# Eight of 22 split projection units computed model tile by model tile beside the first modulation product

## The chip, the cores and the metric

The kernel runs as one program on the 8 cores of one Trainium2 chip. Each core owns 64 of the 512 latent tokens, and reads all weights for itself. The metric is the device time of the slowest core in microseconds (us), as a median of several executions. On each core five engines work side by side: TensorE (PE in the profile, PEld for its weight loads), VectorE (DVE), ScalarE (ACT), GpSimd (POOL, here mostly an issuer of DMAs) and SyncE (SP, an issuer of DMAs). They wait for each other by semaphores, and each engine does its instructions strictly in the order in which they are written. The die of cores 0 to 3 and the die of cores 4 to 7 are told apart in the profile.

## The reference

One layer of a diffusion trunk with 512 latent tokens and 256 context tokens of width 2048. What matters here is its beginning:

```
mod   = silu(c) @ w_ada + b_ada           # 6 x 2048 columns: shift, scale, gate, and again for the MLP
h     = x   * (1 + mod[1])   + mod[0]     # latent tokens, modulated
hc    = ctx * (1 + mod_c[1]) + mod_c[0]   # context tokens, with mod_c from c_ctx and the same weights
z, zc = h @ w_in, hc @ w_in               # q (512 columns), kv (256), rotary key (64), u (1024), v, o (1024), gates (16)
...
c_kv  = rms_norm(z_kv)                    # keys and values of the attention
u     = silu(dwconv_centred(z_u))         # queries and keys of the mLSTM
...                                       # both mixers, w_out, layer norm, gated MLP, layer norm
```

The first two of the six parts of `mod` are needed before anything of `h` exists. The other four parts (columns 4096 on, called ada25 here) are needed later.

## The kernel before

**Names.** P is 128, a model tile is 128 of the 2048 rows that a product sums over, so there are KT = 16 of them. A token axis of 768 is held as 256 context and 512 latent tokens. `ps` is PSUM with its eight banks of 512 columns. "Split" means that a number is held as a rounded part (`_hi`) and the remainder (`_lo`), and that a product takes three passes: hi x hi, lo x hi and hi x lo.

**The first modulation product.** `w_ada`'s first 4096 columns come in as `wada`: eight column steps j of 512 columns, each in four transfers s of 1 MB (a transfer holds 4 model tiles). SP issues them in order, and each waits for the slot's last use (`ada_used`). After transfer s of step j the tensor engine does four products of 32 weight columns side by side in the array; I call this a modulation group, and there are 32. At the end of step j ScalarE copies the result to `mrows` and `turn_rows` turns it into columns. After every second step (q = j // 2) four model tiles of `h` can be made: VectorE makes `modT`, scales its own tokens' `h_own`, and VectorE and ScalarE make `hT_hi` and `hT_lo` from `xT` (`h_mod`, `h_hi`, `h_lo`). `xT` comes in four transfers of 1.5 MB, one after every second step.

**The projection units.** Every column of `w_in` that all tokens need, and those that only the own tokens need, come in as 56 units of 0.5 MB (`z_w`), through three `raw` slots, in the order of the table `UNITS`:

- 22 split units: `krg` (rotary key and gates), `kv` 0 and 1, `u` 0 to 7, two halves each. Such a unit is 128 columns and 8 model tiles; ScalarE rounds it (`hi_part`, writes `w_hi`), VectorE takes the remainder (`lo_part`, writes `w_lo`), and the tensor engine does 24 pairs of a product of 256 and one of 512 columns (`split_unit`, L1472 and L1473).
- 34 units for the 66 own tokens alone: 8 `q`, 16 `o`, 4 `nope`, 4 `rope`, 2 `uk`, a few products each.

The tensor engine starts them after the whole modulation product: first the eight `q` units, then split units and own units by turns. After both halves of a `u` chunk VectorE convolves it over the tokens (`convolve`, L1113 to L1119). After the `kv` chunks their squares are summed on the tensor engine, and VectorE scales them (`norm`, L1100).

**The rest of the modulation** runs on VectorE: 96 chunks of 0.5 MB (`dve_w`, five slots, issued by POOL's `fetch` at L609) are added up one after another into `dve_acc` (`add_ada`, L1088 and L1091). The table `DVE_ADA` says after which unit's place how many of the 96 additions stand on VectorE. After every 16 the tensor engine sums the rows over the partitions (`sum_dve`, L1546).

**What sets the order.** The tables `UNITS`, `SPLIT_AHEAD` (at whose place the hi and lo part of a split unit are made) and `DVE_ADA`, and the queues: on VectorE an addition that waits for its transfer holds up the `lo_part` behind it, and a `convolve` waits for the tensor engine; on SP a `fetch` waits until the slot's unit of three before is used up; on POOL every fetch waits for the additions before it.

**Behind the units** come attention, the mLSTM, the output projection and the MLP, whose weights (`stream`, 148 units of 1 MB) pass through a ring of slots. The change does not touch them.

## Time and profile before

| | |
|---|---|
| median of 3 runs | 1131.04 us (1130.19 to 1138.43) |
| the profiled execution's own time | 1138.73 us |
| span of its slowest core (7) | 1137.1 us |
| PE, DVE, ACT, POOL busy on it | 932.0, 629.2, 366.9, 230.8 us |
| PE weight loads | 572.2 us |
| moved by DMA | 315.71 MB, mean 278 GB/s |

Read it by stage and not as a whole: no engine and no queue is busy all the time, and the limit changes several times. The profiled execution is 7.7 us over the median; 1.6 us of its time lie outside the span. "Granted clock" is the share of the full 2.4 GHz that the tensor engine was given in a stretch; 0.50 is 1.2 GHz.

### The profile page before, as it was taken

Reading aid. Unit: us, or ns where it says so; the run is one execution under the profiler, and the core shown is the slowest. Engines: PE = TensorE matmul, PEld = TensorE weight load, DVE = VectorE, ACT = ScalarE, POOL = GpSimd, SP = SyncE. Lnnn points to the kernel's source line nnn. Section 1 sums busy time; section 2 is a strip of 40 time slices with the busy share of each in tenths; the row PEclk is TensorE's granted clock in tenths of the full one; section 3 lists DMA queues with packets and bytes.
Section 4 is the critical chain, followed back from the end, with each engine's and each line's share of the span. In section 5 each row is a group of like instructions: output and inputs, shape, how many; then the busy total and the mean of one; then the engine's idle time right before and its main releaser. Section 6 shows DMA issues by size and latency. Waiting matters only on the chain.

```text
span 1137.1 us, 12522 instructions; the slowest of 8 cores (1108.1 to 1137.1 us)
## 1 busy us (share of the span) xinstructions
PE 932.0 (82%) x4292; PEld 572.2 (50%) x4292; DVE 629.2 (55%) x616; ACT 366.9 (32%) x383; POOL 230.8 (20%) x217
## 2 busy tenths in 40 slices
PE   2656759999899999979998878698899988876765
PEld 0111218666568988356687544455555555522211
DVE  0022446678746556576764786877887787700003
ACT  0022411133112111322232443357776667500000
POOL 0000022111211111021000090424445544410000
PEclk9955579998788889987899899689999999999998
DMA  8999799766966764985359896379999999999993
GB/s 262 342 337 339 277 301 302 256 215 197 312 246 233 257 228 159 325 290 195 108 170 321 255 316 239 146 250 341 348 339 337 328 346 345 346 333 346 346 336 138
DMA packets 60413, 315.71 MB, mean 278 GB/s; under 512 B 7217, under 2 KB 7865, under 8 KB 36015
## 3 DMA queue, kind: packets, MB, share of 16 engines
q1 hardware_dynamic: 41919, 247.79, 64.4%
q0 software_dynamic: 18432, 67.12, 17.5%
q8 instruction: 36, 0.59, 0.2%
q14 instruction: 26, 0.21, 0.1%
HBM read 314.26 MB, written 0.57 MB: 277 GB/s over the span
## 4 chain that ended last, share of the span: by engine, by line
PE 51%; DMA 29%; DVE 10%; issue 4%; ACT 3%; POOL 2%; SPq 0%; DVEq 0%; POOLq 0%; ACTq 0%
DMA ring<-stream 13%; PE ps L1819 13%; PE ps L1473 10%; DMA wada<-ada 10%; DVE ring_lo L1310 5%; PE ps L1472 5%; PE ps L1489 2%; DMA wv<-w_v 2%; ACT s_hi L897 2%; DMA raw<-z_w 2%; PE ps L1803 2%; PE ps L1546 1%; PE ps L1923 1%; PE ps L1448 1%; PE ps L1650 1%
## 5 line engine op out<-in xcount | busy, mean ns | idle before, releaser
L1310 DVE TENSOR_TENSOR ring_lo<-ring,s_hi 128x2048 fp32r<-128x2048 f32 (+1 forms) x107 | 258.1, 2440 | 66.4 <-ACT s_hi L897 66.4
L897 ACT ACTIVATE s_hi<-ring 128x2048 fp32r<-128x2048 f32 (+1 forms) x107 | 197.8, 1862 | 87.4 <-PE ps L1819 67.9
L1819 PE MATMUL ps<-s_hi,x_st 128*128 128x512 f32 (+1 forms) x352 | 143.7, 414 | 32.9 <-DVE ring_lo L1310 32.5
L1819 PE MATMUL ps<-ring_lo,x_st 128*64 128x512 f32 (+1 forms) x352 | 138.8, 405 | 0.0
L609 POOL DMA_DIRECT2D dve_w<-ada x96 | 51.0, 531 | 393.0 <-DVE dve_acc L1091 240.1
L1091 DVE SCALAR_TENSOR_TENSOR dve_acc<-dve_w,cT_s,dve_acc 128x1024 f32<-128x1024 f32 x90 | 115.4, 1282 | 27.2 <-DMA dve_w<-ada 22.2
L1923 PE MATMUL ps<-ring,h_all 128*64 128x512 f32 x352 | 84.1, 601 | 38.4 <-DMA ring<-stream 37.3
L1448 PE MATMUL ps<-wada,cpad 128*32 128x512 f32 x256 | 60.0, 1027 | 60.6 <-DMA wada<-ada 60.6
L1819 PEld LDWEIGHTS ps<-s_hi,x_st 128*128 128x128 f32 (+1 forms) x352 | 59.1, 168 | 80.4 <-issue 54.0
L703 ACT ACTIVATE w_hi<-raw 128x1024 fp32r<-128x1024 f32 x22 | 23.3, 1058 | 184.3 <-DMA raw<-z_w 184.3
L1356 DVE TENSOR_TENSOR down_sb<-ps,gate 128x512 f32<-128x512 f32 x2 | 1.4, 692 | 131.5 <-PE ps L1923 131.5
L1473 PE MATMUL ps<-hT_lo,w_hi 128*128 128x512 f32 x176 | 73.8, 419 | 0.0
L1473 PE MATMUL ps<-hT_hi,w_hi 128*128 128x512 f32 x176 | 73.8, 419 | 0.0
L1473 PE MATMUL ps<-hT_hi,w_lo 128*128 128x512 f32 x176 | 73.7, 419 | 0.0
L1923 PEld LDWEIGHTS ps<-ring,h_all 128*64 128x64 f32 x352 | 24.8, 136 | 95.4 <-issue 95.3
L1819 PE MATMUL ps<-s_hi,x_lo 128*66 128x512 f32 x176 | 71.4, 406 | 0.0
L1472 PE MATMUL ps<-hT_hi,w_hi 128*128 128x256 f32 x176 | 56.3, 320 | 9.7 <-DVE w_lo L1000 9.6
L1000 DVE TENSOR_TENSOR w_lo<-raw,w_hi 128x1024 fp32r<-128x1024 f32 x22 | 26.9, 1223 | 64.8 <-ACT w_hi L703 64.5
L1819 PEld LDWEIGHTS ps<-ring_lo,x_st 128*64 128x64 f32 (+1 forms) x352 | 49.2, 140 | 25.0 <-issue 1.8
L1021 DVE TENSOR_TENSOR modT<-ps,vecs 128x4 f32<-128x4 f32 x8 | 1.2, 157 | 107.4 <-PE ps L1435 107.4
L1489 PE MATMUL ps<-raw,h_own 128*66 128x512 f32 x96 | 52.7, 692 | 7.9 <-DMA raw<-z_w 6.1
L1448 PEld LDWEIGHTS ps<-wada,cpad 128*32 128x32 f32 x256 | 7.2, 138 | 102.5 <-issue 102.3
(268 smaller groups left out, 1605.8 us busy)
## 6 DMA issues: line engine op xcount, KB each, us to landing
ring<-stream SPq DMA_DIRECT2D x148, 1024.0 KB, 17.6
dve_w<-ada POOLq DMA_DIRECT2D x96, 512.0 KB, 6.1
wada<-ada SPq DMA_DIRECT2D x32, 1024.0 KB, 13.5
raw<-z_w SPq DMA_DIRECT2D x56, 512.0 KB, 6.7
late_w<-ada POOLq DMA_DIRECT2D x32, 512.0 KB, 5.8
wv<-w_v SPq DMA_DIRECT2D x16, 512.0 KB, 5.5
xT_s<-xT SPq DMA_DIRECT2D x4, 1536.0 KB, 15.0
xnat_s<-xnat SPq DMA_DIRECT2D x16, 384.0 KB, 8.5
```

The costliest lines, as they stand in the source:

```text
L609: pool.dma_start(dve_w[m % ADA_SLOTS][:], io["ada25"][i, k]).then_inc(dve_w_in[m % ADA_SLOTS], 16)
L703: nc.scalar.activation(w_hi[:, s % 2, :], raw[:, n % RAWS, :], ACT.Copy).then_inc(hi_ready, 1)
L897: nc.scalar.activation(s_hi[:, n % HI, cols], ring[SLOT_OF[n]][:, cols], ACT.Copy).then_inc(s_hi_ready, 1)
L1000: nc.vector.tensor_tensor(w_lo[:, s % 2, :], raw[:, n % RAWS, :], w_hi[:, s % 2, :].bitcast(F32), ALU.subtract).then_inc(lo_ready, 1)
L1091: nc.vector.scalar_tensor_tensor(acc[:], w[:], cT[:, k:k + 1], acc[:], ALU.mult, ALU.add)\
L1310: nc.vector.tensor_tensor(ring_lo[SLOT_OF[n]][:, cols], ring[SLOT_OF[n]][:, cols], s_hi[:, n % HI, cols].bitcast(F32), ALU.subtract).then_ ...
L1448: mm = nc.tensor.matmul(ps[32 * k:32 * k + 32, j % 2, :], cpad[:, 4 * s + k, :], wada[:, s, k, :], start=(s == 0), stop=(s == 3))
L1472: nc.tensor.matmul(ps[:, 2 + x % 2, 0:CTX], lhs, hh[:, kt, 0:CTX], start=first, stop=last)
L1473: mm = nc.tensor.matmul(ps[:, x % 2, :], lhs, hh[:, kt, CTX:TOK], start=first, stop=last)
L1489: mm = nc.tensor.matmul(ps[0:NT, bank, :], h_own[:, flat(kt, NT)], raw[:, n % RAWS, e * 512:(e + 1) * 512], start=(kt == 0), stop=(kt == K ...
L1819: mm = nc.tensor.matmul(dst[0:rows, :], lhs, w[:, cols], start=first and p == 0, stop=last and p == len(stationary) - 1)
L1923: mm = nc.tensor.matmul(ps[r * OWN:(r + 1) * OWN, c, :], h_all[:, f, :], ring[SLOT_OF[n]][:, cols], start=(f == 0), stop=(f == FC - 1))
```

## The change

Eight of the 22 split units (`krg`, `kv` 0, `kv` 1 and `u` 0, two halves each) get another shape and place. The four 128-column chunks are cut by model tile instead: an `early` unit (q, p) holds the four model tiles 4q to 4q + 3 of two chunks (p = 0: `krg` and `kv` 0; p = 1: `kv` 1 and `u` 0). It is as large as a split unit and has as many products. All four chunks are open at once, in banks 0 to 5; the modulation groups use bank 6 alone and the turned rows bank 7.

- An early unit is done in four parts of 12 products, one model tile each (`early_part`). From modulation group 10 on one part stands behind each group, so parts 0 to 21 stand inside the modulation product; parts 22 and 23 follow it, then two `q` units, then the last two early units (their `h` tiles come last), then the other six `q` units.
- `turn_rows(j)` follows step j at once (before, it stood one step later). `mrows` has two rows of slots for eight.
- SP fetches raw units 0 to 6 between the `wada` transfers (`FETCH_BESIDE`). `hi_part` and `lo_part` of the early units stand between the pieces of `h` on ScalarE and VectorE.
- The first `dve_w` transfer needs no wait and starts with the kernel; transfers 1 and 2 wait for the end of the modulation product as before; from transfer 3 on POOL waits for the scaled `kv` (`normed`), because the squares and roots of `kv` now lie where `dve_w` 3 and 4 do.
- `DVE_ADA` gives the additions by weights. Three stand ahead of the first `u` unit, 93 behind it. Before, 39 stood ahead of `u` 1.
- The sum over the squares of `kv`, the swap of the rotary key, the steps on the gates and the bias additions are put to other units.

```diff
+CHUNKS = [("krg", 0), ("kv", 0), ("kv", 1), ("u", 0)]
+QUAD = 4
...
+UNITS = [("early", q, p) for q in range(3) for p in range(2)] + [("q", 0, 0), ("q", 0, 1), ("early", 3, 0), ("early", 3, 1)]
+UNITS += [("q", c, h) for c in range(1, QK) for h in range(2)]
...
+FETCH_BESIDE = {1: [0, 1], 2: [2], 3: [3], 4: [4], 5: [5], 6: [6]}
...
+EARLY_FROM = 4 * 2 + 2
...
-    for _ in range(1 if UNITS[_n] in HEAVY else 2):
-        DVE_ADA.setdefault(_n, []).append(divmod(_m, KT))
-        _m += 1
+    _to = round(IN_STREAM * KT * sum(_weight[:_n + 1]) / sum(_weight))
+    for _x in range(_m, _to):
+        DVE_ADA.setdefault(_n, []).append(divmod(_x, KT))
+    _m = _to
...
             def fetch(m):
 
                 i, k = divmod(m, KT)
-                if m == 0:
+                if m == 1:
                     pool.wait_ge(ada_used, 32)
                 elif m == 3:
-                    pool.wait_ge(h_lo_ready, KT)
+                    pool.wait_ge(normed, 2)
...
+            def early_part(g):
+
+                q, p, e = g // (2 * QUAD), g // QUAD % 2, g % QUAD
+                s = split_index(UNITS.index(("early", q, p)))
+                kt = QUAD * q + e
+                pe.wait_ge(lo_ready, s + 1)
+                pe.wait_ge(h_lo_ready, kt + 1)
+                for i in range(2):
+                    for r, (lhs, hh) in enumerate(passes3(s, (2 * e + i) * P)):
+                        first, last = kt == 0 and r == 0, kt == KT - 1 and r == 2
+                        nc.tensor.matmul(ps[:, 4 + p, i * CTX:(i + 1) * CTX], lhs, hh[:, kt, 0:CTX], start=first and i == 0,
+                                         stop=last, skip_group_check=True)
+                        mm = nc.tensor.matmul(ps[:, 2 * p + i, :], lhs, hh[:, kt, CTX:TOK], start=first, stop=last)
+                if e == QUAD - 1:
+                    mm.then_inc(split_done, 1)
...
             pe.wait_ge(act_own, 2)
             for j in range(8):
-                if j >= 2:
-                    pe.wait_ge(rows_kept, j - 1)
                 for s in range(4):
                     pe.wait_ge(ada_in[s], 16 * (j + 1))
                     for k in range(4):
-                        mm = nc.tensor.matmul(ps[32 * k:32 * k + 32, j % 2, :], cpad[:, 4 * s + k, :], wada[:, s, k, :],
+                        mm = nc.tensor.matmul(ps[32 * k:32 * k + 32, 6, :], cpad[:, 4 * s + k, :], wada[:, s, k, :],
                                               start=(s == 0), stop=(s == 3))
                     mm.then_inc(ada_used, 1)
-                if j:
-                    turn_rows(j - 1)
-            turn_rows(7)
+                    g = 4 * j + s - EARLY_FROM
+                    if g >= 0:
+                        early_part(g)
+                turn_rows(j)
+            for g in range(32 - EARLY_FROM, 3 * 2 * QUAD):
+                early_part(g)
```

**The tensor engine inside the modulation product**, third column step, before. A modulation group is a row and the row "x3" under it:

```order
L1448 MATMUL ps<-wada,cpad 32x512 [waits ada_in1]
L1448 MATMUL ps<-wada,cpad 32x512 x3
L1448 MATMUL ps<-wada,cpad 32x512 [waits ada_in2]
L1448 MATMUL ps<-wada,cpad 32x512 x3
L1448 MATMUL ps<-wada,cpad 32x512 [waits ada_in3]
```

The same place in the changed program, where L1509 is the modulation group and L1492 and L1494 are the pairs of an early part:

```order
L1509 MATMUL ps<-wada,cpad 32x512 [waits ada_in2]
L1509 MATMUL ps<-wada,cpad 32x512 x3
L1492 MATMUL ps<-hT_hi,w_hi 128x256 [waits lo_ready,h_lo_ready]
L1494 MATMUL ps<-hT_hi,w_hi 128x512
L1492 MATMUL ps<-hT_lo,w_hi 128x256
L1494 MATMUL ps<-hT_lo,w_hi 128x512
L1492 MATMUL ps<-hT_hi,w_lo 128x256
L1494 MATMUL ps<-hT_hi,w_lo 128x512
```

Six more rows like the last six follow, and then the next group. So from here on each group is parted from the next by twelve products that wait for `h` and for a remainder.

**POOL's transfers for the later modulation**, before:

```order
L609 DMA dve_w_88<-ada 128x1024 [waits ada_used]
L609 DMA dve_w_89<-ada 128x1024
L609 DMA dve_w_90<-ada 128x1024
L609 DMA dve_w_91<-ada 128x1024 [waits h_lo_ready]
L609 DMA dve_w_92<-ada 128x1024
```

And in the changed program:

```order
L629 DMA dve_w_88<-ada 128x1024
L629 DMA dve_w_89<-ada 128x1024 [waits ada_used]
L629 DMA dve_w_90<-ada 128x1024
L629 DMA dve_w_91<-ada 128x1024 [waits normed]
L629 DMA dve_w_92<-ada 128x1024
```

The wait of the fourth transfer moved from the last `h` tile to the scaled `kv`, and all 92 transfers behind it with it.

**VectorE around the scaling of `kv`**, before (the remainder of the first half of `u` 1, an addition, the scaling, the convolution of `u` 0):

```order
L1000 TENSOR_TENSOR w_lo<-raw,w_hi 128x1024 [waits hi_ready,split_done]
L1091 SCALAR_TENSOR_TENSOR dve_acc_97<-dve_w_89,cT_s,dve_acc_97 128x1024 [waits dve_w_in1,dve_ada_done]
L1100 RECIPROCAL rms_kv<-rms_kv 128x768 [waits root_ready]
L1103 SCALAR_TENSOR_TENSOR zkv<-zkv,vecs,rms_kv 128x768 [waits dve_own]
L1103 SCALAR_TENSOR_TENSOR zkv<-zkv,vecs,rms_kv 128x768
L1113 TENSOR_SCALAR uT<-ps,vecs 128x256 [waits split_done]
```

And in the changed program, from the remainder of the second half of `u` 1 on:

```order
L1022 TENSOR_TENSOR w_lo<-raw,w_hi 128x1024 [waits hi_ready,split_done]
L1177 RECIPROCAL stat<-stat 66x1 [waits root_ready]
L1127 RECIPROCAL rms_kv<-rms_kv 128x768 [waits root_ready]
L1130 SCALAR_TENSOR_TENSOR zkv<-zkv,vecs,rms_kv 128x768 [waits dve_own]
L1130 SCALAR_TENSOR_TENSOR zkv<-zkv,vecs,rms_kv 128x768
L1118 SCALAR_TENSOR_TENSOR dve_acc_97<-dve_w_91,cT_s,dve_acc_97 128x1024 [waits dve_w_in3,dve_ada_done]
L1118 SCALAR_TENSOR_TENSOR dve_acc_97<-dve_w_92,cT_s,dve_acc_97 128x1024 [waits dve_w_in4,dve_ada_done]
L1118 SCALAR_TENSOR_TENSOR dve_acc_97<-dve_w_88,cT_s,dve_acc_97 128x1024 [waits dve_w_in0,dve_ada_done]
L1118 SCALAR_TENSOR_TENSOR dve_acc_97<-dve_w_89,cT_s,dve_acc_97 128x1024 [waits dve_w_in1,dve_ada_done]
```

Behind the scaling a run of nine additions (broken by steps on the gates) now stands ahead of the next remainder, that of `u` 2, and the first of them is the one whose transfer waits for the scaling.

## Rows read from the trace of the kernel before

**Rows 1.** Spans and granted clock of two cores.

```profile
core 5: 1108.1 us, clock 0.960
core 7: 1137.1 us, clock 0.890
```

**Rows 2.** Busy time by stretch, core 7; the first line names the columns.

```profile
core 7: us, PE busy (x) PEld busy (x) DVE busy (x) ACT busy (x) POOL busy (x), PEclk, DMA share, GB/s
...
49.10:52.50 3.40, 1.06 (x8) 0.19 (x8) 0.00 (x0) 0.00 (x0) 0.00 (x0) 1.00 1.02 323
73.00:130.00 57.00, 36.29 (x157) 9.80 (x156) 13.80 (x28) 12.94 (x20) 0.00 (x0) 0.50 0.99 342
131.00:168.60 37.60, 22.87 (x49) 8.49 (x49) 18.14 (x24) 8.57 (x13) 7.07 (x13) 0.73 0.82 261
168.60:262.20 93.60, 91.08 (x439) 67.12 (x439) 63.65 (x64) 22.24 (x28) 15.18 (x29) 0.97 0.78 259
262.20:454.30 192.10, 184.21 (x974) 147.50 (x973) 121.93 (x136) 31.66 (x37) 29.73 (x57) 0.84 0.68 233
280.00:320.00 40.00, 34.87 (x142) 22.89 (x141) 24.95 (x26) 4.24 (x4) 8.44 (x16) 0.76 0.96 315
...
750.00:1108.00 358.00, 296.07 (x1308) 160.81 (x1308) 189.91 (x82) 174.04 (x137) 120.84 (x77) 0.99 1.00 341
```

**Rows 3.** TensorE in order of time inside the modulation product: start, us, what.

```profile
44.87 3.87 PE L1448 MATMUL ps<-wada,cpad 128*32 128x512 f32 x16
49.55 1.06 PE L1448 MATMUL ps<-wada,cpad 128*32 128x512 f32 x8 [0.82 <-DMA wada<-ada]
...
128.91 1.94 PE L1448 MATMUL ps<-wada,cpad 128*32 128x512 f32 x8 [1.00 <-DMA wada<-ada]
130.77 3.58 PE L1435 MATMUL ps<-vecs,mrows 128*128 128x2 f32 x16
```

**Rows 4.** The same view, from the first split unit to the attention.

```profile
168.94 0.63 PE L1473 MATMUL ps<-hT_hi,w_hi 128*128 128x512 f32 x1
...
169.58 0.63 PE L1473 MATMUL ps<-hT_lo,w_hi 128*128 128x512 f32 x1
...
188.02 0.39 PE L1473 MATMUL ps<-hT_lo,w_hi 128*128 128x512 f32 x1
...
188.37 0.39 PE L1473 MATMUL ps<-hT_hi,w_lo 128*128 128x512 f32 x1
188.60 1.88 PE L1489 MATMUL ps<-raw,h_own 128*66 128x512 f32 x4
...
260.32 2.27 PE L1489 MATMUL ps<-raw,h_own 128*66 128x512 f32 x4
...
454.26 0.82 PE L1635 MATMUL ps<-ident,zkv 128*128 128x128 f32 x6
```

**Rows 5.** ScalarE's rounding of a raw unit, 131 to 456 us, busy us, mean ns, idle before.

```profile
L703 ACT ACTIVATE w_hi<-raw 128x1024 fp32r<-128x1024 f32 x22 | 23.3, 1058 | 184.3 <-DMA raw<-z_w 184.3
```

**Rows 6.** VectorE in order of time: last four h tiles, first and last row.

```profile
134.46 0.16 DVE L1021 TENSOR_TENSOR modT<-ps,vecs 128x4 f32<-128x4 f32 x1 [9.48 <-PE ps L1435]
...
141.84 0.96 DVE L1011 TENSOR_TENSOR hT_lo<-xmod,hT_hi 128x768 fp32r<-128x768 f32 x1 [0.52 <-ACT hT_hi L686]
```

**Rows 7.** Time to landing of the 56 raw transfers (L472).

```profile
DMA to landing us min/median/max: 3.6/6.7/16.7
```

**Rows 8.** VectorE's groups by line, 131 to 456 us, same columns.

```profile
L1091 DVE SCALAR_TENSOR_TENSOR dve_acc<-dve_w,cT_s,dve_acc 128x1024 f32<-128x1024 f32 x88 | 112.8, 1282 | 27.1 <-DMA dve_w<-ada 22.2 <-DVE soft L1055 0.2
L1000 DVE TENSOR_TENSOR w_lo<-raw,w_hi 128x1024 fp32r<-128x1024 f32 x22 | 26.9, 1223 | 64.8 <-ACT w_hi L703 64.5 <-DVE gf L1070 0.2
L1113 DVE TENSOR_SCALAR uT<-ps,vecs 128x256 f32<-128x256 f32 (+1 forms) x16 | 10.1, 670 | 18.2 <-PE ps L1473 18.2
L1119 DVE SCALAR_TENSOR_TENSOR uT<-ps,vecs,uT 128x255 f32<-128x255 f32 (+1 forms) x16 | 9.1, 612 | 0.8
...
L1100 DVE RECIPROCAL rms_kv<-rms_kv 128x768 f32<-128x768 f32 x1 | 4.9, 4946 | 0.0
```

## What the change will do to the time

> **What bounds the kernel now.** I read the spans of the cores first: core 7 takes 1137.1 us at a mean clock of 0.890 and core 5 takes 1108.1 at 0.960 [rows 1], so the slow cores are those with the lower clock, and the sum must be made for one of them; I take core 7. Then the busy time by stretch. In the modulation product DMA is the limit (share 0.99, 342 GB/s), TensorE is busy for 36.29 of 57 us, and at a clock of 0.50, which is 1.2 GHz [rows 2]. From 131 to 168.6 us nobody is: TensorE works 22.87 of 37.60 us at eight `q` units whose transfers come late [rows 2]. From there to 454.3 us TensorE is the limit: 91.08 of 93.60 and 184.21 of 192.10 us busy [rows 2]. Behind 750 us DMA is the limit again, share 1.00 [rows 2], and its transfers are released by TensorE's progress through a ring. So what makes attention start earlier (it follows the units at 454.3) moves the rest forward by the same, and the question is: when does TensorE get there in the changed kernel? Call the end of the last modulation group T0; it is 130.8 now (128.91 + 1.94) [rows 3].
>
> **The first part: eight units beside the modulation product.** A pair of products (256 and 512 columns) takes 0.35 us from start to start at full clock (188.02 to 188.37) and 0.64 at the low one (168.94 to 169.58) [rows 4]. An early part is six pairs: 2.10 or 3.84 us. A modulation group takes 1.94 us (two take 3.87) [rows 3], but the one of eight instructions that ran in the only fast window took 1.06 [rows 2], at 49.1. One turning of rows takes 3.58/2 = 1.8 us [rows 3].
> DMA: seven `raw` transfers and one `dve_w` move into a stretch that DMA limits: 8 x 0.524 MB / 342 GB/s = 12.3 us. That alone puts T0 at 143.
> TensorE: the first part stands behind group 10, which comes at about 54 us (now at 49.55 [rows 3], plus 4.6 for three of the added transfers). From there it has 22 groups with parts, and six turnings, each with a copy of some 0.6 us (an estimate from the rounding's 1.06 on twice the columns [rows 5]) that it now waits for. At full clock: 22 x 3.16 + 6 x 2.4 = 84 us, to 138. At the low clock: 22 x 5.78 + 14.4 = 142 us, to 196. The truth is between, and the two ends are not equally near: DMA delivers a group each 3.9 us, so at the low clock TensorE would be busy without a pause, and in the trace the clock rose just behind 3.87 us without a pause [rows 2, 3]. I take one group in seven at the low clock, 84 + 22 x 2.62/7 = 92 us: **T0 = 146**, three us behind what DMA would allow. The range is 143 to 156.
> The waits in a part (for `h` and the remainder) I cost at nothing: four `h` tiles take 8.3 us from the first `modT` to the last remainder (134.46 to 142.8) [rows 6], and the turning that releases them stands two groups, some 8 us, ahead of the first part that needs the first of them. If that cover is gone, it costs up to 3 us at each of three places.
>
> Here a rule speaks against the change. The trace has the low clock in the whole modulation product, with a pause before nearly each group. The Trainium skill ("TensorE: Matmul & The Clock Gate", section "HAM oscillation — how this bites in real kernels") says that a loop whose tile of work is shorter than its wait for data falls back to the slow clock in every tile. By the rule T0 would be 196; the trace agrees with it for the loop as it is. Whether it still holds with 3.16 us of work each 3.9 us is open, and this is the slow rival below.
>
> **From T0 to the first `u` unit.** TensorE has parts 22 and 23 (4.2 us) and two `q` units (1.88 each) [rows 4], so it is busy until T0 + 10.6 with the turning. Raw 8 is issued by SP only after T0, since SP waits there for the end of the modulation; a landing takes 3.6 to 6.7 us [rows 7], I take 5. ScalarE has its rounding here ahead of the last four `h` tiles, so these begin at T0 + 7, and raw 9, released by the first `q` unit, holds up the last of them until T0 + 18.5. So the seventh early unit ends at T0 + 20.6, the eighth at T0 + 29. Six `q` units are left; three have their data, the others wait for a slot and a landing: T0 + 42. Then the sum for `kv` (3.2, an estimate from a `q` unit's 1.88 on two thirds of the columns) and, by the same landing and the two roundings (1.06 and 1.22) [rows 5, 8], **`u` 1 starts at T0 + 45 = 191**. Before, it started at 262.2, behind the narrow unit at 260.32 [rows 4]. But the eight `o` units that stood ahead of it and two row sums are still to do, 10 x 1.9 = 19 us. On TensorE alone the kernel is thus 262.2 - 191 - 19 = 52 us ahead, and the end of the units would be 402.
>
> **What gives some of it back: the later modulation.** Of 96 additions 93 now stand behind the scaling of `kv`. The reciprocal (4.9 us) [rows 8] and two multiplications (about 1 us each, an estimate from the remainder's 1.22 on a third more columns) end at T0 + 57 = 203. Only then POOL asks for transfer 3, and VectorE, which needs it ahead of the remainder of `u` 2, has nothing for 4 us; then nine additions, steps on the gates (10 us, an estimate for some fifteen instructions of the size of L1119 [rows 8]) and the convolution of `u` 1 stand there. TensorE is through with `u` 1 and its neighbours at T0 + 70 and gets `u` 2 at about T0 + 89: 19 us idle, at one place.
> From 203 on three limits run side by side. **VectorE:** busy 18.14 + 63.65 + 121.93 = 203.7 us between 131 and 454 [rows 2]; less the `h` tiles (8), eight remainders (8 x 1.22), one convolution (about 2 x (0.67 + 2 x 0.61) = 3.8), rotary key and biases (4, an estimate from rows of its size), the scaling (6.8) and three additions (3.8): 168 us. **TensorE:** 211 us counted from 191, to 402, as above. **DMA:** until the last convolution 85 additions and 32 raw units, 117 x 0.524 = 61.3 MB. The rate that this mix has reached where it was asked for is 315 GB/s, share 0.96 [rows 2], at 280 us: 195 us. At the rate of the unasked stretch, 259 GB/s, it is 237 us, at the tail's 341 it is 180. I take 195, because the transfers will be asked for without a pause: five slots hold 2.6 MB, 7.7 us of transfer, more than a convolution and a remainder take. So the end of the units is 203 + 4 + 195, and behind the last convolution's data 3.5 + 11 us (convolution, and five short units on TensorE): **416**, against 454.26 now [rows 4]. DMA is the limit of this stage, a little ahead of TensorE.
>
> **The sum.** 454.3 - 416 = 38 us. Behind that the chain is the same: 1138.7 - 38 = 1100.7 for the profiled execution. That stands 7.7 us over the median of 1131.04, so the forecast for the median is **1093 us** (1131 - 38). With T0 between 143 and 156 and the transfers between 180 and 208 us it lies between 1075 and 1116.
>
> **Rivals.**
> *The middle stays with TensorE.* If the transfers reach the tail's rate, 402 is the end: 52 us, 1079. If the clock of cores like 7 (0.84 in the middle, where cores like 5 have more) rises too because TensorE pauses for VectorE, 184 us of work at 0.84 would be 29 us shorter at full clock; I take 18 of them: 1061 to 1079. For it: the mean DMA rate needed is only 8% over the 315. Against it: the 19 us at `u` 2, and that three queues must never wait for each other.
> *The middle costs more.* Additions, remainders and convolutions stand in one strict order on VectorE, and a convolution waits for TensorE while a remainder holds TensorE up. If only the mean rate of before is reached (237 us), 42 us go and the gain with them: 1108 to 1135.
> *The slow clock.* In the parts' loop the clock stays at 1.2 GHz. T0 is 196, all else the same: 1093 + 50 = 1143, slower than before. It decides from T0 = 184 on, which is when four fifths of the 22 groups run at the low clock (54 + 14.4 + 22 x 5.26). For it: the granted 0.50 from 73 to 130 us [rows 2]. Against it: at that clock the work would fill the time, and the clock rose behind just such a filled stretch.
> *The change doesn't do what it says.* The parts wait in the loop for `h`, remainders or raw slots, modulation groups behind them wait too, SP's transfers stop, and part of the 22 x 2.10 = 46 us of work is still added to the end: T0 up to 170, 1117. For it: SP's fetches in the loop wait for remainders ahead of `wada` transfers. Against it: each of these remainders is made about two steps before.
>
> **How the numbers follow.** Forecast 0.52 (its own range 1078 to 1108), the better middle 0.13, the costlier middle 0.20, the slow clock 0.07, parts that pile up 0.08. The range leaves out the slow clock, the end of the costlier middle and of the better one: 1070 to 1128. A measurement of this kernel can tell about 1% from no change. Faster by over 1% is under 1120: 0.52 + 0.13 + a good half of the 0.20 + half of the 0.08 = 0.80. Within 1%: 0.11. Slower by over 1% (over 1142): most of the slow clock and some of the rest, 0.09.
>
> **What the profile of the changed kernel would show.** The last modulation group ending near 146 and a granted clock well over 0.5 from 60 us on, with groups of 1.06 us; DMA share still near 0.97 there. The first product of `u` 1 near 191. The fourth `dve_w` transfer issued near 203, and TensorE idle for 10 to 20 us before `u` 2, released by VectorE. Then a DMA share over 0.9 until 400 and VectorE's additions waiting for `dve_w`. Attention's first product near 416. Wrong would be: T0 over 160, or TensorE's idle time in the middle over 40 us in all, or a later stage that gets longer.

## The result, and the profile after

The changed kernel takes **1138.98 us** (median of 18 runs), the kernel before 1132.76 (median of 18 runs beside them). The ratio is **1.005, with a 95% interval of 1.0027 to 1.0072**: no gain. I had forecast 1093 us, 1070 to 1128. Two later sets of runs on other chips gave 0.993 (0.990 to 0.996) and 1.010 (1.006 to 1.015), so about 1% between chips is part of the answer, and all three lie far from the forecast's 0.966. Executions in which the cores of a die show a lower granted clock and a span over 1% longer are left out of the ratios, and since cores 4 to 7 were in that state in the first set of experiments, cores 0 to 3 are given for it as well.

The times of the profiled executions, slowest core and mean of the eight:

| | before | changed |
|---|---|---|
| span of the slowest core | 1137.1 | 1139.3 |
| last modulation group ends, mean | 130.8 | 150.0 |
| `u` 1 starts, mean | - | 197.3 |
| `u` 2 starts, mean | - | 247.8 |
| units end, mean (range) | 447.1 (432.8 to 454.4) | 449.9 (442.0 to 458.1) |
| from there to the end, mean | 678.9 | 679.0 |

The stages behind the units did not move, so everything is decided before 458 us. I take core 2, the slowest. First its granted clock and span, beside core 7, which the prediction was made for (they answer to [rows 1]):

```profile
core 2: 1139.3 us, clock 0.918
core 7: 1128.6 us, clock 0.931
```

The same stretches as in [rows 2], moved to where the changed kernel has them: the loop with early parts, the `q` units and `u` 1, the pause at `u` 2, the middle, and the last units.

```profile
core 2: us, PE busy (x) PEld busy (x) DVE busy (x) ACT busy (x) POOL busy (x), PEclk, DMA share, GB/s
54.00:152.00 98.00, 83.56 (x473) 51.36 (x470) 21.30 (x35) 19.57 (x28) 0.00 (x0) 0.86 0.92 302
152.00:215.00 63.00, 57.98 (x258) 39.63 (x259) 29.17 (x38) 26.82 (x33) 1.06 (x2) 0.97 0.44 136
222.00:253.00 31.00, 1.04 (x4) 0.18 (x2) 24.31 (x29) 0.00 (x0) 4.75 (x9) 0.55 0.66 215
253.00:431.00 178.00, 153.87 (x776) 114.22 (x776) 128.30 (x130) 27.75 (x35) 38.52 (x73) 0.93 0.90 299
431.00:458.00 27.00, 14.87 (x131) 14.02 (x130) 18.64 (x29) 0.67 (x2) 5.28 (x10) 0.81 0.89 285
```

Read the last two columns downward. For 63 us DMA moves 136 GB/s, less than half of the 302 of the loop before it. TensorE is at work there and so looks like the limit, but this is where traffic is being put off. In the 31 us behind it TensorE does 1 us of work. Then DMA has a share of 0.90 for 178 us and TensorE, at 0.93, no longer fills its time.

The loop, in order of time on TensorE (answers to [rows 3]): a group with an early part's first and last product, the next group and the last one, and then two of the three groups that followed a long pause (the third started at 139.07).

```profile
76.01 1.06 PE L1509 MATMUL ps<-wada,cpad 128*32 128x512 f32 x8
77.00 0.39 PE L1492 MATMUL ps<-hT_hi,w_hi 128*128 128x256 f32 x1
...
78.99 0.40 PE L1494 MATMUL ps<-hT_hi,w_lo 128*128 128x512 f32 x1
79.31 1.07 PE L1509 MATMUL ps<-wada,cpad 128*32 128x512 f32 x8
...
150.88 1.06 PE L1509 MATMUL ps<-wada,cpad 128*32 128x512 f32 x8
```

```profile
70.76 1.93 PE L1509 MATMUL ps<-wada,cpad 128*32 128x512 f32 x8 [4.98 <-DMA wada<-ada]
104.58 1.94 PE L1509 MATMUL ps<-wada,cpad 128*32 128x512 f32 x8 [3.90 <-DMA wada<-ada]
```

A group and its part repeat each 3.3 us (76.01 to 79.31), the group at 1.06, so the clock is at its upper level, 2.4 GHz. From 60 us on only the three groups behind a pause of 4 to 5 us take 1.93. The Trainium skill ("TensorE: Matmul & The Clock Gate", section "HAM oscillation — how this bites in real kernels") lets a loop whose work is shorter than its wait fall back in every tile; the trace agrees for the loop before ([rows 3], 1.94), and here, where the work fills the wait, the rule's condition is gone and so is the low clock.

Now POOL and VectorE at the place where the time goes. POOL's `dve_w` transfers, with the idle time ahead of each and what ended it:

```profile
152.56 1.06 POOL L629 DMA_DIRECT2D dve_w<-ada  x2 [150.24 <-PE ps L1509]
215.56 2.61 POOL L629 DMA_DIRECT2D dve_w<-ada  x5 [61.95 <-DVE zkv L1130]
...
241.23 0.53 POOL L629 DMA_DIRECT2D dve_w<-ada  x1 [6.45 <-DVE dve_acc L1118]
...
254.60 0.53 POOL L629 DMA_DIRECT2D dve_w<-ada  x1 [10.06 <-DVE dve_acc L1118]
```

And VectorE from the scaling of `kv` to the remainder of `u` 2 (L1022):

```profile
208.00 4.95 DVE L1127 RECIPROCAL rms_kv<-rms_kv 128x768 f32<-128x768 f32 x1 [1.84 <-ACT rms_kv L762]
213.06 1.95 DVE L1130 SCALAR_TENSOR_TENSOR zkv<-zkv,vecs,rms_kv 128x768 f32<-128x768 f32 x2
220.72 1.28 DVE L1118 SCALAR_TENSOR_TENSOR dve_acc<-dve_w,cT_s,dve_acc 128x1024 f32<-128x1024 f32 x1 [5.72 <-DMA dve_w<-ada]
...
232.41 1.28 DVE L1118 SCALAR_TENSOR_TENSOR dve_acc<-dve_w,cT_s,dve_acc 128x1024 f32<-128x1024 f32 x1 [1.50 <-DMA dve_w<-ada]
233.61 1.74 DVE L1075 SCALAR_TENSOR_TENSOR gf<-gf,soft 4x1536 f32<-4x1536 f32 x1
235.46 3.69 DVE L1080 TENSOR_TENSOR_SCAN soft<-gf 4x256 f32<-4x256 f32 x4
239.39 4.06 DVE L1118 SCALAR_TENSOR_TENSOR dve_acc<-dve_w,cT_s,dve_acc 128x1024 f32<-128x1024 f32 x3 [0.24 <-DVE soft L1080]
243.37 1.26 DVE L1146 TENSOR_SCALAR uT<-ps,vecs 128x256 f32<-128x256 f32 x2
...
247.03 1.20 DVE L1083 TENSOR_TENSOR gi<-gi,soft 4x1024 f32<-4x1024 f32 x1
...
251.62 1.23 DVE L1022 TENSOR_TENSOR w_lo<-raw,w_hi 128x1024 fp32r<-128x1024 f32 x1 [0.24 <-DVE gf L1095]
```

So POOL is silent for 62 us, VectorE waits 5.7 us for the first transfer and 0.6 to 1.8 for each of the next five, and only then come the gate steps, three additions, the convolution and more gate steps, all ahead of the one instruction that `u` 2 needs. While VectorE does the first gate steps and then the convolution with the second ones, POOL waits 6.45 and 10.06 us for a free buffer. The waits of TensorE over the whole part up to the attention say the same (waiting line, releaser, us in total, times, longest):

```profile
PE ps L1534 <- DVE w_lo L1022: 50.9, 6, 30.0
PE ps L1588 <- DVE qr L1211: 9.8, 2, 8.4
```

In the kernel before, core 7, the wait for remainders was 9.6 us:

```profile
PE ps L1472 <- DVE w_lo L1000: 9.6, 3, 6.8
```

VectorE's own group of additions (answers to the first of [rows 8]; there the idle time was 27.1 us, of which 22.2 for data):

```profile
L1118 DVE SCALAR_TENSOR_TENSOR dve_acc<-dve_w,cT_s,dve_acc 128x1024 f32<-128x1024 f32 x90 | 115.4, 1282 | 40.8 <-DMA dve_w<-ada 36.2
```

### The profile page after: what moved, and what is told of

It reads as the page before. It is cut to its first block, busy times and chain, and to the rows that moved or that the text cites. A ratio compares the mean times of both kernels' runs of the same rounds, so it can differ in the third digit from the quotient of the medians.

```text
span 1139.3 us, 12571 instructions; the slowest of 8 cores (1118.6 to 1139.3 us)
## 1 busy us (share of the span) xinstructions
PE 901.6 (79%) x4292; PEld 560.7 (49%) x4292; DVE 630.5 (55%) x616; ACT 365.9 (32%) x383; POOL 230.8 (20%) x217
## 4 chain that ended last, share of the span: by engine, by line
PE 43%; DMA 30%; DVE 15%; issue 6%; ACT 4%; POOL 1%; DVEq 0%; SPq 0%; POOLq 0%; ACTq 0%
PE ps L1880 14%; DMA ring<-stream 12%; DMA wada<-ada 8%; DVE ring_lo L1344 6%; DMA dve_w<-ada 4%; DMA raw<-z_w 4%; PE ps L1494 3%; DVE dve_acc L1118 3%; ACT s_hi L919 3%; PE ps L1535 2%; PE ps L1864 2%; PE ps L1509 2%; PE ps L1984 2%; PE ps L1492 2%; PE ps L1534 1%
## 5 line engine op out<-in xcount | busy, mean ns | idle before, releaser
L1022 DVE TENSOR_TENSOR w_lo<-raw,w_hi 128x1024 fp32r<-128x1024 f32 x22 | 26.9, 1221 | 157.1 <-ACT w_hi L714 149.8
L1509 PE MATMUL ps<-wada,cpad 128*32 128x512 f32 x256 | 45.2, 785 | 45.5 <-DMA wada<-ada 45.5
L1534 PE MATMUL ps<-hT_hi,w_hi 128*128 128x256 f32 x112 | 35.2, 314 | 51.0 <-DVE w_lo L1022 50.9
L1534 PEld LDWEIGHTS ps<-hT_hi,w_hi 128*128 128x128 f32 x112 | 22.5, 201 | 58.5 <-issue 58.4
L647 POOL TENSOR_TENSOR conv<-gT,vecs 128x256 f32<-128x256 f32 x11 | 24.6, 2238 | 126.5 <-ACT gT L966 126.5
L1535 PE MATMUL ps<-hT_hi,w_hi 128*128 128x512 f32 x112 | 46.3, 414 | 0.0
L1535 PE MATMUL ps<-hT_hi,w_lo 128*128 128x512 f32 x112 | 46.1, 412 | 0.0
L1535 PE MATMUL ps<-hT_lo,w_hi 128*128 128x512 f32 x112 | 45.9, 410 | 0.0
L1553 PE MATMUL ps<-raw,h_own 128*66 128x512 f32 x96 | 44.2, 595 | 1.2 <-DMA raw<-z_w 1.1
```

The lines of the kernel that those rows point to most:

```text
L1022: nc.vector.tensor_tensor(w_lo[:, s % 2, :], raw[:, n % RAWS, :], w_hi[:, s % 2, :].bitcast(F32), ALU.subtract).then_inc(lo_ready, 1)
L1509: mm = nc.tensor.matmul(ps[32 * k:32 * k + 32, 6, :], cpad[:, 4 * s + k, :], wada[:, s, k, :], start=(s == 0), stop=(s == 3))
L1534: nc.tensor.matmul(ps[:, 2 + x, 0:CTX], lhs, hh[:, kt, 0:CTX], start=first, stop=last)
L1535: mm = nc.tensor.matmul(ps[:, x, :], lhs, hh[:, kt, CTX:TOK], start=first, stop=last)
L1553: mm = nc.tensor.matmul(ps[0:NT, bank, :], h_own[:, flat(kt, NT)], raw[:, n % RAWS, e * 512:(e + 1) * 512], start=(kt == 0), stop=(kt == K ...
```

## The experiments

**Theory A** (mine, from the traces): the transfers of the modulation, put off behind the scaling of `kv` while DMA idles, limit what follows. **Theory B**: VectorE's single order does, at `u` 2 above all, and bytes don't. **Theory C**: a lower granted clock of TensorE takes the gain. "Units' end" is the mean over the eight cores of the end of the last `uk` product in the profiled execution. Unedited, the changed kernel gave 449.9, 443.2 and 448.4 in three executions: differences under some 7 us between single executions are not told apart.

### Smaller transfers, smaller additions, both, and the control

Edit of `a_tx`, in POOL's `fetch`, and of `a_add`, in `add_ada`; `a_both` and `b_both` have both, in the changed kernel and in the one before.

```diff
-pool.dma_start(dve_w[m % ADA_SLOTS][:], io["ada25"][i, k]).then_inc(dve_w_in[m % ADA_SLOTS], 16)
+w = ADA if m < ADA_SLOTS else 128
+pool.dma_start(dve_w[m % ADA_SLOTS][:, 0:w], io["ada25"][i, k][:, 0:w]).then_inc(dve_w_in[m % ADA_SLOTS], 16)
...
-nc.vector.scalar_tensor_tensor(acc[:], w[:], cT[:, k:k + 1], acc[:], ALU.mult, ALU.add)\
+n = ADA if m >= IN_STREAM * KT else 128
+nc.vector.scalar_tensor_tensor(acc[:, 0:n], w[:, 0:n], cT[:, k:k + 1], acc[:, 0:n], ALU.mult, ALU.add)\
```

Expected of small transfers: 

> The changed kernel with one edit: the `dve_w` transfers from the sixth on bring 128 of their 1024 columns, so 91 transfers are 64 KB instead of 524 KB and 41.8 MB of traffic are gone from the middle (the additions keep their size and add the wrong data; the output is not the reference's). Theory A (the middle is limited by the bytes that were put behind the scaling of `kv`): additions find their data, the 30.0 us of idle time before `u` 2 shrink to some 20 (VectorE's order alone), the pair cycle of 31 us falls to about 26, the units end near 433 instead of 458 and the time is near 1113. Theory B (VectorE's single order of additions, remainders and convolutions limits the middle, and bytes do not): the units end at 450 or later, time within 8 us of the changed kernel's 1139. Theory C (a lower granted clock of TensorE takes the gain): the clock in the middle stays near 0.92 and so do the times.

Expected of small additions: 

> The changed kernel with one edit: VectorE's 96 additions of the modulation in the units' part work on 128 of 1024 columns (about 0.25 instead of 1.28 us each, an estimate by the columns; the rest of the row is left out, the output is not the reference's). All transfers keep their size. Some 95 us of VectorE's work are gone. Theory B (VectorE's order): the units end 25 us or more earlier, near 430, and the time falls to about 1110. Theory A (bytes): the transfers still have to come, 61 MB behind 215 us; the units end 0 to 20 us earlier, 438 to 458, time 1120 to 1139. Theory C (clock): no change.

Expected of both: 

> The changed kernel with both edits, small transfers and small additions (seven eighths of the modulation's sums in the units' part are left out, so the output is not the reference's). Then only TensorE, its remainders and the raw units are left. Both theories A and B: `u` 1 near 200, no idle time over 6 us at `u` 2, the units end near 400 (the 52 us of TensorE's gain less the 6 to 9 us by which the modulation loop and `u` 1 are late), time near 1084. Theory C (clock or power limit): TensorE busy through the middle at a lower granted clock than 0.92, and the units' end over 420.

Expected of the control: 

> The control: the kernel before with the same two edits (small transfers from the sixth on, small additions; the same part is left out). There the middle was TensorE's (184 of 192 us busy), so theories A and B both say: 5 to 12 us faster than the kernel before, most of it from `q` units and waits ahead of 262 us; the units end at 442 to 449 on the core whose chain ended at 454. If it gains as much as the changed kernel does by the same edits (over 30 us), the loss is not the change's own.

Measured (medians, beside 1151.45 for the kernel before on this chip; in brackets the units' end on cores 0 to 3 alone; the units' ends of "changed" and "before" are from the traces of other chips):

| | time | `u` 2 starts | units' end |
|---|---|---|---|
| changed | - | 247.8 | 449.9 (452.8) |
| `a_tx` | 1116.29 | 241.5 | 419.6 (415.0) |
| `a_add` | 1128.73 | 240.5 | 436.9 (436.9) |
| `a_both` | 1104.93 | 235.2 | 408.3 (405.8) |
| before | 1151.45 | - | 447.1 (451.0) |
| `b_both` | 1124.19 | - | 430.6 (427.4) |

Bytes are worth 30 us, VectorE's time 13, both together 42; on cores 0 to 3 it is 38, 16 and 47, and counted from the mean of the three unedited executions (447) it is 28, 10 and 39. So the order of the two is clear and the size of the smaller one is not. A holds for the larger share, more than I expected of it (420, not 433), and B for the smaller one. `a_both` ended later than I expected: 408 and 1104.93 us, not 400 and 1084. TensorE's longest wait in it is still 19.1 us, at `u` 2, where I had said under 6. Two things are left ahead of `u` 2's remainder: the gate steps and the convolution in VectorE's order, and the transfers that POOL still asks for only behind the scaling, of which the fourth and fifth keep their full size. The first addition there waits 4.89 us for the fourth:

```profile
215.16 0.35 DVE L1120 SCALAR_TENSOR_TENSOR dve_acc<-dve_w,cT_s,dve_acc 128x128 f32<-128x128 f32 x1 [4.89 <-DMA dve_w<-ada]
```

The control gained more than the 5 to 12 us I expected: its units end 16 us earlier.

Theory C does not hold. Between 255 and 400 us the changed kernel had 0.92 to 0.94 on all eight cores, above the 0.84 that the forecast had taken for core 7's middle. In `a_tx` cores 0 to 3 had 0.98 to 1.00 there, and TensorE was busy for 136 to 141 of the 145 us instead of 122 to 127: the clock rose where the waits went.

### Where the kernel before gets its 16 us

The same trace view of core 2, 255 to 400 us: the kernel before, and then `b_tx`, the kernel before with small transfers alone.

```profile
255.00:400.00 145.00, 141.51 (x692) 110.11 (x691) 94.33 (x99) 26.35 (x30) 23.32 (x44) 0.80 0.73 248
```

```profile
255.00:400.00 145.00, 137.60 (x781) 107.54 (x781) 102.00 (x114) 28.12 (x32) 26.32 (x49) 0.96 0.38 120
```

Expected: 

> The kernel before with small `dve_w` transfers alone from the sixth on (128 of 1024 columns, wrong data; additions unchanged). It splits what the control with both edits showed: there the granted clock between 255 and 400 us was 1.00 on core 2, where the kernel before shows 0.80, and the units ended near 427 instead of 451. If the traffic beside it holds TensorE's clock down, this run has the clock at 0.95 or more there and the units end at 425 to 432. If VectorE's additions hold it down, the clock stays at 0.85 or less and the end near 448. If the gain came from waits and not from the clock, TensorE's busy time in the stretch falls and its clock does not rise.

Measured: 1119.89 us against 1128.37, ratio 0.992 (0.988 to 0.995), units' end 430.8. It looked as if traffic held TensorE's clock down: 248 GB/s with 0.80, 120 GB/s with 0.96. But these two traces are from different chips. A second trace of the kernel before (`b_again`), and then a pair on one chip, tested it.

Expected of the kernel before again: 

> The kernel before once more, unedited, so that its trace stands beside those of the changed versions from the same chip. What the theories say of it: if traffic decides TensorE's clock in the middle, cores with 0.80 to 0.9 between 255 and 400 us are seen again, the units end between 432 and 455 by core (mean 441 to 448), and the cores with the lower clock are the later ones. If the 0.80 was an accident of one execution, all cores show 0.9 or more.

Expected of the pair: 

> The kernel before, unedited, on the same chip as the run below, for its trace. Two traces of it, from two chips, showed a granted clock of 0.80 to 0.85 between 255 and 400 us on six and on four of the eight cores, and 0.96 to 0.99 on the others. If that comes with the kernel, at least three cores show 0.80 to 0.85 here too and end the units 10 us or more behind the others.

> The kernel before with small transfers for the additions (the same edit and the same part left out as in the first run with this edit), beside an unedited one from the same chip. If traffic decides, no core is under 0.92 between 255 and 400 us while the unedited kernel has some at 0.80 to 0.85, and the units end 10 to 20 us earlier in the mean. If the chip decides, both runs show the same clock on the same cores, and the units' ends differ by less than 8 us.

`b_again` had 0.81 to 0.85 on cores 0 to 3 and 0.96 on the others, units' end 446.3 (time 1139.08, its chip's kernel before 1138.75). On the chip of the pair the unedited kernel `b_third`, core 2:

```profile
255.00:400.00 145.00, 137.53 (x774) 106.98 (x773) 103.84 (x112) 29.20 (x33) 25.34 (x48) 0.98 0.81 271
```

None of its cores is under 0.95, with all the traffic; time 1127.37, units' end 439.0. `b_tx_again` beside it: 0.96 to 1.00, 1122.32 (0.995, 0.992 to 0.998), units' end 431.4. So traffic alone does **not** bring the clock down: 263 to 274 GB/s went with 0.95 to 0.99. The lower clocks that the traffic reading needed in `b_third` did not come, and the units' ends differ by 7.6 us where it needed 10 to 20; what came is the other branch that I had written down, that the chip decides. Whether less traffic would lift the clock on a chip that shows 0.80 was not tried. Of the 16 us, some 8 go with the cores at 0.80 in the execution that was profiled (447.1 against 439.0 in `b_third`), and 8 with the transfers. Both are differences of single executions, and hardly more than the 7 us above.

The 0.80 is a level of its own, and not a mixture of full and half. Between 320 and 360 us each product of 512 columns on core 6 takes 0.43 or 0.44 us, where [rows 4] has 0.39 at full clock and 0.63 at the low one. Cores 4 and 6 of the kernel before, one die, over 60 us in which TensorE hardly paused:

```profile
300.00:360.00 60.00, 58.19 (x327) 46.12 (x326) 38.74 (x40) 10.10 (x13) 11.09 (x21) 1.00 0.82 276
...
300.00:360.00 60.00, 59.62 (x285) 46.43 (x284) 36.14 (x39) 9.93 (x12) 8.98 (x17) 0.81 0.77 257
```

The Trainium skill ("TensorE: Matmul & The Clock Gate", section "Seeing it yourself", its passage on the peak-current limiter) tells of a third level, 13/16 of the full clock, for the whole die once three of its cores run dense products. The 0.81 fits that number. That a whole die goes there together fits `b_again` (cores 0 to 3 low) but not the first trace, where cores 6 and 7 had 0.81 and 0.80 and cores 4 and 5 of the same die 0.98 and 0.99; and with the same products `b_third` was never there. The measurement decides: in these traces the level came on pairs of neighbouring cores.

### Moving the wait, the additions, the gate steps

`c_gate`: POOL asks for transfer 3 behind the last `h` remainder again, with four buffers instead of five so that the squares and roots of `kv` keep a place. `c_early`: besides, 16 additions ahead of the scaling instead of 3. `c_later`: only a thinner stretch of additions behind `u` 1.

```diff
-ADA_SLOTS = 5
+ADA_SLOTS = 4
...
-                    pool.wait_ge(normed, 2)
+                    pool.wait_ge(h_lo_ready, KT)
```

The tables of `c_early` (its first line) and of `c_later`:

```diff
+_soon = {EARLY1: 5, EARLY1 + 1: 8, EARLY1 + 3: 10, EARLY1 + 4: 12, EARLY1 + 5: 14, EARLY1 + 6: 16}
...
+_weight = [w * (0.35 if EARLY1 + 6 < n < 21 else 1.0) for n, w in enumerate(_weight)]
```

Expected: 

> The changed kernel with one wait moved: POOL asks for transfer 3 behind the last `h` remainder (as the kernel before does) and no longer behind the scaling of `kv`; for it the squares and roots of `kv` share other columns of the scratch memory and one of five `dve_w` buffers goes. The additions stand where they stood. My theory (bytes put off behind the scaling are what costs): four buffers are full when the additions begin, so the additions behind the scaling no longer wait for 5 to 10 us, `u` 2 starts 6 to 12 us earlier (mean of the cores 247.8 now), and the units end about as much earlier, at 440 (mean now 450), time near 1129. If VectorE's order alone decides, the end stays at 447 or later.

> The changed kernel with the moved wait of the run above and 16 of the 96 additions ahead of the scaling of `kv` (3 now), so that 6.8 MB more come in the stretch from 152 to 220 us in which DMA moves 140 to 150 GB/s. My theory (bytes): 13 transfers at the middle's 300 GB/s are 23 us less behind the scaling, and with the gate the units end at 418 to 428 instead of 450, time near 1110, faster than both kernels by 2%. Rival (VectorE's order alone): 13 additions are 17 us of VectorE; where they stand ahead of `u` 1's remainder they make `u` 1 as much later as the middle gets shorter: the end stays at 440 or later.

> The changed kernel with the additions between `u` 1 and `u` 2 thinned out (5 instead of 12 behind the start of `u` 1 and ahead of `u` 2, the others spread behind). Theory bytes: the idle time at `u` 2 shrinks from 30 to some 15 us, but the transfers are only asked for later (five buffers), so the later pairs take longer and the units end at 446 to 456 as now (mean 450). Theory VectorE's order: the 10 us saved ahead of `u` 2 are kept to the end, 440 or earlier.

Measured on one chip, beside 1128.37 for the kernel before:

| | time | ratio (95%) | `u` 2 starts | units' end |
|---|---|---|---|---|
| `c_gate` | 1135.25 | 1.007 (1.003 to 1.011) | 240.7 | 452.0 |
| `c_early` | 1127.77 | 1.001 (0.995 to 1.006) | 244.3 | 441.1 |
| `c_later` | 1130.97 | 1.002 (1.000 to 1.004) | 236.0 | 443.9 |

The unedited changed kernel was not run on this chip, and its own ratio lies between 0.993 and 1.010 by chip, so the three are compared with each other, and their units' ends with the changed kernel's only beyond 7 us. In `c_gate` `u` 2 came 7 us earlier and nothing of it was left at the end, where I had expected 440: only four more transfers were asked for ahead of the scaling (seven, not three), and a buffer was missing behind, which this run can't separate. `c_early` gained 11 us on it at the units' end, not the 23 I expected of 13 transfers: its 16 additions also made `u` 1 four us later (201.3), and `u` 2 still stood behind the gate steps, a wait of 20.3 us on core 2. `c_later` did no worse than `c_early` with one weight changed, which theory A did not expect; its 6 us to the changed kernel's 449.9 are within what single executions differ by.

`c_gates` moves VectorE's gate steps behind the remainders of `u` 2, and `c_best` has all: gate steps, early buffers, 16 early additions, thin stretch.

```diff
-                if n > U1:
-                    while step < min(8, 3 * (n - U1)):
+                if n > U1 + 3:
+                    while step < min(8, 3 * (n - U1 - 3)):
```

Expected of the yardstick beside them: 

> The changed kernel once more, unedited, as the yardstick for the two runs below on the same chip: ratio to the kernel before 1.003 to 1.008, `u` 2 behind an idle time of 25 to 32 us, units' end 445 to 452 in the mean of the cores, clock from 255 to 400 us at 0.90 to 0.95.

> The changed kernel with one move: VectorE's eight steps on the gates (13.5 us in the trace of the changed kernel, taken as 10 in the prediction) stand behind the remainders of both halves of `u` 2 instead of ahead of the first, and what hangs on them (ScalarE's exponential, TensorE's turning of columns, SP's transfer of the rows) three units later. No work is added or removed. If VectorE's order costs what it does at `u` 2: `u` 2 starts 12 to 15 us earlier (mean 248 now) and half of that or more is kept to the units' end, 438 to 444. If bytes alone limit the middle, as the run with the moved wait suggests (there `u` 2 came 7 us earlier and the end did not), the end stays at 447 to 453 and the time with it.

> The three edits together: buffers asked for behind the last `h` remainder, 16 additions ahead of the scaling of `kv`, few additions (about 5) from `u` 1 until `u` 2's remainder, gate steps behind `u` 2's remainders. Bytes and order are then both relieved: 16 additions early gave 9 us at the units' end (441), thinning gave 6 (444). I expect `u` 2 to start near 230, units' end at 422 to 432, time 1.0 to 2.0% under the kernel before. If the end stays at 440, a third limit holds the middle (raw buffers or POOL's queue), and TensorE's waits there name it.

| | time | ratio (95%) | `u` 2 starts | units' end |
|---|---|---|---|---|
| `a_again` | 1130.08 | 0.993 (0.990 to 0.996) | 243.6 | 443.2 |
| `c_gates` | 1126.72 | 0.990 (0.987 to 0.993) | 234.9 | 440.8 |
| `c_best` | 1116.17 | 0.983 (0.975 to 0.991) | 226.2 | 430.8 |

The yardstick missed what I had said of it (1.003 to 1.008). The gate steps alone bring `u` 2 9 us forward, not the 12 to 15 expected, and the end 2, not half or more. That is how it looks where bytes limit what comes after: a wait removed in front is given back behind. But the two ends differ by less than single executions do, and cores 2 and 3 had 0.80 in `c_gates`, so this alone doesn't show it; `c_gate` points the same way. With the bytes moved and the stretch ahead of `u` 2 thinned as well, 12 us are left at the end, beyond that margin. Core 2 of `c_best`, first its waits and then two stretches of it:

```profile
PE ps L1590 <- DVE qr L1213: 7.3, 2, 6.0
PE ps L1536 <- DVE w_lo L1024: 5.9, 4, 2.6
```

```profile
152.00:200.00 48.00, 39.85 (x148) 23.28 (x146) 29.79 (x38) 14.77 (x22) 6.33 (x12) 0.93 0.72 233
...
255.00:400.00 145.00, 137.54 (x619) 99.28 (x618) 99.69 (x101) 22.93 (x27) 29.54 (x56) 0.80 0.88 295
```

The wait for remainders is 5.9 us where it was 50.9, DMA moves 233 GB/s where it idled at 140, and on this core TensorE is the limit again, at 0.80. So it is on core 3 (0.79); the six others had 0.93 to 0.95, and TensorE was busy there for 125 to 129 of the 145 us.

### The last units, and the better version again

`c_tail` spreads five of the ten additions between the `rope` units over the units ahead; `c_full` is `c_best` with four fewer there.

```diff
+_weight = [w * (0.5 if UNITS.index(("u", 7, 0)) < n < NU - 3 else 1.0) for n, w in enumerate(_weight)]
```

Expected: 

> The changed kernel, unedited, again the yardstick on the chip of the two runs below. Ratio to the kernel before anywhere from 0.99 to 1.008, as two chips gave 1.005 and 0.993; the units end at 442 to 451 in the mean of the cores, and the stretch from the last split unit to the units' end is 20 to 27 us by core.

> The changed kernel with one edit: of the ten additions that stand from the first `rope` unit to the last one, five are spread over the units ahead. It asks whether the last stretch (27 us on core 2 where I had predicted 14.5) is VectorE's order. If it is, the stretch from the last split unit to the units' end falls by 5 to 7 us and the end with it by 3 to 7 (mean of the cores near 443). If the bytes limit, the five transfers are wanted earlier, the last split unit comes 3 to 6 us later and the end stays where it is, within 2 us of the yardstick.

> The version with all three edits (early buffers and 16 early additions, thin stretch ahead of `u` 2, gate steps behind it) and additions moved out of the `rope` units, four fewer there. On the last chip the version without the fourth edit had a ratio of 0.983 to the kernel before, units' end 430.8. Expected: 0.978 to 0.986, units' end at 426 to 431, and under the yardstick of this chip by 1.0 to 1.6%.

> The version with three edits (early buffers and early additions, thin stretch ahead of `u` 2, gate steps behind it) a second time, on another chip. It had a ratio of 0.983 to the kernel before. Expected 0.980 to 0.992, whichever chip; over 0.995 would mean that its gain does not hold.

| | time | ratio (95%) | last split unit to units' end | units' end |
|---|---|---|---|---|
| `a_third` | 1142.32 | 1.010 (1.006 to 1.015) | 21.1 to 26.5 | 448.4 |
| `c_tail` | 1135.90 | 1.005 (1.000 to 1.010) | 19.4 to 22.0 | 449.3 |
| `c_full` | 1119.28 | 0.992 (0.990 to 0.994) | - | 434.2 |
| `c_best_again` (another chip) | 1122.53 | 0.994 (0.992 to 0.996) | - | 435.1 |

The yardstick's 1.010 lies just over what I had said of it (0.99 to 1.008). `c_tail` shortened the last stretch by 3 us, not 5 to 7, and the units' end stayed, as the bytes have it; its time is 6 us lower than the yardstick's, with intervals that overlap, and the traces don't show where that would come from. `c_full` misses its expected ratio by a little (0.992 for 0.978 to 0.986) and its units' end too (434 for 426 to 431), but beside the changed kernel on its chip it is 1.8% faster, and `c_best` on its own 1.0%. Against the kernel before the three-edit version has 0.983 and 0.994 on two chips, so it beats it on both, and by how much depends on the chip. Against the changed kernel `c_best` was run on one chip only. On the second chip it fell just outside what I expected (0.980 to 0.992).

## Why the prediction was wrong, step by step

The forecast's terms on one line, with core 2 of the changed kernel; the sum closes.

| step | predicted | measured | adds |
|---|---|---|---|
| T0, last modulation group ends | 146 | 151.9 | +6 |
| `u` 1 starts | T0 + 45 = 191 | 200.6 | +4 |
| scaling done, first late transfer used | 203, 207 | 215.0, 220.7 | +4 |
| from there to the end of the last split unit (predicted: its data) | 195 | 210.6 | +16 |
| from there to the units' end | 14.5 | 26.8 | +12 |
| units' end | 416 | 458.1 | +42 |

**The loop was right in kind.** The clock rose and stayed but for a few groups, the slow rival and the pile-up rival did not come. T0 is 4 us late in the mean. The term behind it assumed 342 GB/s and a group each 3.9 us; the loop ran at 302, and from 61.65 to 150.88 us a group came each 4.5 us. TensorE waits 4 to 5 us for `wada` at three places, and its own 3.3 us per group then stand behind the wait and not beside it.

**From T0 to `u` 1 and the scaling**: 49 us for 45, 14.4 for 12. Small.

**The step that failed is the middle**: "I take 195, because the transfers will be asked for without a pause". They were not. From the end of the scaling to `u` 2's start 38.0 us pass on core 2 where the working had 32: 11 us of waits for data instead of 4, the rest of the work nearly as said. TensorE idles 30.0 us there for 19. For those 31 us DMA moves 215 GB/s and not 315, as no buffer comes free while VectorE does the gate steps and the convolution (POOL's 6.45 and 10.06 us above). Behind it the rate was 299, not 315, and the mean from 215 to 431 us 284: the forecast's 61.3 MB take 216 us at that rate, which is the stretch. So the bytes were counted rightly, and the rate was not. TensorE's idle time in the middle, which the forecast called a sign of being wrong from 40 us on, was 50.9 us for remainders alone. My own rival, the costlier middle, describes what came in kind; I gave it 0.20. The rate did not fall as far as its 259, and yet 1139 us lies over its 1108 to 1135, since the terms ahead and behind were short too. Where I argued that the transfers would be asked for without a pause ("five slots hold 2.6 MB, 7.7 us of transfer, more than a convolution and a remainder take") I left the gate steps out of the comparison, though I had priced them at 10 us in the same section (9.6 us of them stand ahead of `u` 2, in two pieces, with the convolution beside one).

**The last units**: 14.5 us was wrong by 12. I counted a convolution and five short units; ten additions with their waits stand between the `rope` units, TensorE waits 9.8 us for VectorE there. By `c_tail` this term does not look separate: shortened by 3 us, it returned nothing at the units' end, as if it were the same limit seen at its end.

**The lead of TensorE, 52 us, was half real.** With the modulation's work made small in both, the units end at 408.3 changed and at about 431 before: 22 us. The forecast put the end by TensorE at 402, and with `u` 1 4 us late `a_both` comes near it at 408. That is luck in part: 402 counted no wait and core 7's low clock, and in `a_both` core 2 waited 22.6 us for remainders at a clock of 1.00. The larger error is on the side of before: 454.3 was core 7 of an execution in which six cores ran at 0.80 to 0.82 in the middle; in `b_third` all cores end by 442.9. The changed kernel never showed that level in its three traces (0.92 to 0.94 on all cores). One could think that the ratio of the two kernels follows the low clock of the one before, but the traces don't say so: six low cores stand beside a ratio of 1.005 and four beside 0.993. Why the ratio moves by 1 to 2% between chips stays open.

What took the gain away is shown by removal: bytes some 30 us and VectorE's time some 13 of the 42 that separate the changed kernel from the version with both made small, each to within about 7; in the kernel before the transfers cost 8. And it is shown by moving: with buffers and additions early and the gate steps behind, 12 us came back with all work done.

## What to carry to other kernels

When work of one engine is moved forward, add up the bytes and the other engines' instructions that move back in exchange, and look for the stretch in which DMA falls idle: 63 us at 136 GB/s were the price here. A stage that will be limited by DMA must have its buffers released evenly, so compare what the buffers hold with the longest run of unrelated instructions on the engine that frees them, every one counted. And don't count a removed wait as gained where bytes limit what follows: here 9 us at `u` 2 left 2 at the end until bytes were moved too.

## What the runs showed of the hardware

TensorE's clock in the same kernel, same stretch: 0.80 on some cores, 0.98 and 0.99 on others of the same die, and 0.95 or more on all eight of another chip (medians of the kernel before by chip: 1128 to 1139, and 1151 in the first experiments). The level of 0.81 always came on two neighbours together: cores 0 to 3 and 6 and 7 in the kernel before, 0 to 3 in `b_again`, 2 and 3 alone in `c_best` and `c_gates`. Two traces from different chips suggested traffic as the cause; a pair on a third chip had 0.95 or more with and without the traffic. What sets the level stays open.

A loop of 1.06 us groups with 2.2 us parts between them held the full clock at a period of 3.3 us, where 1.94 us groups with waits between them had stayed at half.
